# Four row slots with earlier loads, and earlier window-query parts, in a fused attention layer on eight cores

## The edit

Row tiles get four slots: the two of before, and two more in a place that the keys and values take over later; so the first key part on ScalarE that writes there waits until all rows are squared. Rows 0 and 1 keep their planned load time. A later row is planned for loading 10 us ahead of its square in place of 6 us, but not ahead of the last latent product; rows 2 and 3 wait for that product, rows from 4 on for the square of the row four before. The planned times of `q_win_high` and `q_win_low`, after the end of each `qs` product, go from 1 and 2.8 us to 0.5 and 1.5 us, so they come ahead of some other parts in the orders of ScalarE and VectorE.

```diff
-ROW_SLOTS = 2
+ROW_SLOTS, ROW_FIRST_SLOTS = 4, 2
...
-    "qs": [(1, "q_win_high"), (2.8, "q_win_low")],
+    "qs": [(0.5, "q_win_high"), (1.5, "q_win_low")],
...
-ROW_FIRST, ROW_EVERY = 53.0, 3.9
+ROW_FIRST, ROW_EVERY, ROW_LEAD = 53.0, 3.9, 10.0
...
     for r in range(NT - SLOTS):
         time = ROW_FIRST + ROW_EVERY * r
-        add(time - 6, "load_row", r)
+        add(time - 6 if r < ROW_FIRST_SLOTS else max(time - ROW_LEAD, end["lat", NT - 1] + 0.8 + 0.4 * (r - ROW_FIRST_SLOTS)), "load_row", r)
         add(time, "row_square", r)
...
+            [("keys_and_values", [P, 8, D], F32), ("rows_more", [P, ROW_SLOTS - ROW_FIRST_SLOTS, D], F32)],
...
-        x_sq, rows, ol_hi, ol_lo = overlay([("x_sq", [P, SQ_SLOTS, KT, P], F32)], [("rows", [P, ROW_SLOTS, D], F32)],
+        x_sq, rows, ol_hi, ol_lo = overlay([("x_sq", [P, SQ_SLOTS, KT, P], F32)], [("rows", [P, ROW_FIRST_SLOTS, D], F32)],
...
+        def row_slot(r):
+
+            i = r % ROW_SLOTS
+            return rows[:, i, :] if i < ROW_FIRST_SLOTS else rows_more[:, i - ROW_FIRST_SLOTS, :]
...
             def load_row(r):
                 if r >= ROW_SLOTS:
                     sp.wait_ge(row_squared, r - ROW_SLOTS + 1)
+                elif r >= ROW_FIRST_SLOTS:
+                    sp.wait_ge(*banks.full(("lat", NT - 1)))
                 else:
                     sp.wait_ge(x_summed, SLOTS)
-                sp.dma_start(rows[:, r % ROW_SLOTS, :], a["x_rows"][r]).then_inc(row_here[r % ROW_SLOTS], 16)
+                sp.dma_start(row_slot(r), a["x_rows"][r]).then_inc(row_here[r % ROW_SLOTS], 16)
...
             def row_square(r):
                 act.wait_ge(row_here[r % ROW_SLOTS], 16 * (r // ROW_SLOTS + 1))
-                row, t = rows[:, r % ROW_SLOTS, :], TILES[SLOTS + r]
+                row, t = row_slot(r), TILES[SLOTS + r]
...
             def kp_high(b):
                 act.wait_ge(*banks.full(("kp", b)))
+                if b == 0:
+                    act.wait_ge(row_squared, NT - SLOTS)
```

More of the change, by code:

```diff
@@ L400, in layer @@
         (x_lo, x_raw, x_hi, w_lat, q_win, kw_hi, kw_lo, vw_hi, vw_lo, _, w_end_raw, x_own, e_tok, ht_hi, ht_lo, w_end_lo,
-         w_end_hi, k_hi, k_lo, v_lo, v_hi, k_rot, k_rot_lo) = overlay(
+         w_end_hi, _, rows_more, k_hi, k_lo, v_lo, v_hi, k_rot, k_rot_lo) = overlay(
             [("x_lo", [P, X_SLOTS, KT, P], F32R)],
```

## The program it belongs to

```python
u = rms_norm(h, pre_norm)
cq, ckv, kr, g_mla, q_s, k_s, v_s, g_swa = split(u @ w_in)
o_mla = mla_attention(cq, ckv, kr, ...) * silu(g_mla)     # block-causal, 4 heads
o_swa = swa_attention(q_s, k_s, v_s, sinks, rel_bias) * silu(g_swa)   # window of 128, 8 heads
y = concat([o_mla, o_swa]) @ w_out
h = h + rms_norm(y, post_norm)
e = rms_norm(p @ ple_proj, ple_norm)
h = h + sigmoid(h @ ple_gate) * e
```

## Baseline

| | before |
|---|---|
| time, median of 3 | 245.19 us |
| the profiled execution's own time | 244.82 us |
| its span, slowest core (core 2) | 243.0 us |
| spans of cores 0 to 7 | 238.6, 242.9, 243.0, 241.9, 240.1, 237.3, 240.5, 239.0 us |
| granted clock of cores 0 to 7 | 0.993, 0.992, 0.972, 0.986, 0.979, 0.998, 0.991, 0.979 |
| TensorE busy | 226.5 us (93%) |
| VectorE busy | 174.8 us (72%) |
| ScalarE busy | 156.4 us (64%) |
| row loads, 512 KB each | 12, median 5.5 us from issue to landing |
| weight loads into the ring, 512 KB each | 29, median 5.5 us |

### One profiled run, no edit

One profiled execution on the slowest core, in us unless ns is written; L12 is line 12 of the kernel. 1 busy time (PEld: TensorE's weight loads), 2 busy tenths in 40 slices (PEclk: granted clock), 3 DMA queues, 4 the chain that ended last, 5 costly groups with the idle time before them and its releaser, 6 DMA issues.

```text
span 243.0 us, 3988 instructions; the slowest of 8 cores (237.3 to 243.0 us)
## 1 busy us (share of the span) xinstructions
PE 226.5 (93%) x1432; PEld 207.0 (85%) x1432; DVE 174.8 (72%) x289; ACT 156.4 (64%) x339; POOL 48.8 (20%) x76
## 2 busy tenths in 40 slices
PE   6799999969999966999978999999999999999994
PEld 6699999969989965899967978898889888888883
DVE  0276599347598956766999997788775868799444
ACT  3667759269899486479894577575777553576121
POOL 5001100000239064932652000000000003140000
PEclk9799999988999996799999999999999999999999
DMA  5999699992555959474200970000271377581013
GB/s 116 296 337 280 106 340 276 354 322 90 178 220 180 319 188 321 121 183 162 90 0 0 197 282 0 3 0 1 86 303 45 104 233 225 140 301 40 0 58 117
DMA packets 17100, 40.20 MB, mean 165 GB/s; under 512 B 1936, under 2 KB 7968, under 8 KB 17076
## 3 DMA queue, kind: packets, MB, share of 16 engines
q1 hardware_dynamic: 16312, 39.00, 50.3%
q10 hardware_dynamic: 576, 0.79, 1.2%
q0 software_dynamic: 192, 0.14, 0.4%
HBM read 38.49 MB, written 1.44 MB: 164 GB/s over the span
## 4 chain that ended last, share of the span: by engine, by line
PE 73%; DVE 9%; DMA 9%; issue 5%; ACT 3%; SPq 0%; DVEq 0%
PE bank L1394 17%; PE bank L1395 17%; PE bank L1396 17%; PE bank L1418 8%; DMA x_raw<-in_xt 6%; PE bank L1431 4%; PE bank L1571 4%; DMA xs_raw<-in_xt 3%; PE bank L1496 2%; PE bank L1560 2%; PE bank L1559 2%; DVE w_lo L1055 1%; DVE bank L1256 1%; DVE wt_lo L1055 1%; DVE k_lo L1055 1%
## 5 line engine op out<-in xcount | busy, mean ns | idle before, releaser
L1394 PE MATMUL bank<-u_hi,w_hi 128*128 128x256 f32 (+1 forms) x128 | 39.8, 311 | 1.0 <-DVE w_lo L1055 1.0
L1395 PE MATMUL bank<-u_lo,w_hi 128*128 128x256 f32 (+1 forms) x128 | 39.2, 306 | 0.0
L1396 PE MATMUL bank<-u_hi,w_lo 128*128 128x256 f32 (+1 forms) x128 | 39.0, 305 | 0.0
L1394 PEld LDWEIGHTS bank<-u_hi,w_hi 128*128 128x128 f32 x128 | 25.5, 200 | 2.4 <-DVE w_lo L1055 1.5
L809 ACT ACTIVATE w_hi<-w_raw 128x1024 fp32r<-128x1024 f32 x26 | 27.0, 1051 | 0.0
L1055 DVE TENSOR_TENSOR w_lo<-w_raw,w_hi 128x1024 fp32r<-128x1024 f32 x20 | 26.5, 1336 | 0.6 <-ACT w_hi L809 0.5
L1395 PEld LDWEIGHTS bank<-u_lo,w_hi 128*128 128x128 f32 x128 | 25.4, 199 | 0.8
L1396 PEld LDWEIGHTS bank<-u_hi,w_lo 128*128 128x128 f32 x128 | 25.3, 198 | 0.9
L1431 PE MATMUL bank<-w_lat,x_hi 128*128 128x384 f32 x64 | 20.6, 381 | 2.2 <-DVE x_lo L1055 2.2
L809 ACT ACTIVATE wt_hi<-bank 128x512 fp32r<-128x512 f32 x18 | 10.6, 595 | 11.6 <-PE bank L1571 11.6
L1055 DVE TENSOR_TENSOR wt_lo<-bank,wt_hi 128x512 fp32r<-128x512 f32 x18 | 12.4, 689 | 5.1 <-ACT wt_hi L809 4.8
(11 more groups left out here) (258 smaller groups left out, 676.6 us busy)
## 6 DMA issues: line engine op xcount, KB each, us to landing
w_raw<-in_w_tiles SPq DMA_DIRECT2D x29, 512.0 KB, 5.5
x_raw<-in_xt SPq DMA_DIRECT2D x12, 512.0 KB, 8.2
rows<-in_x_rows SPq DMA_DIRECT2D x12, 512.0 KB, 5.5
xs_raw<-in_xt SPq DMA_DIRECT2D x3, 512.0 KB, 9.7
w_more_raw<-in_w_tiles SPq DMA_DIRECT2D x3, 512.0 KB, 4.5
w_spare_raw<-in_w_tiles SPq DMA_DIRECT2D x2, 512.0 KB, 3.3
x_own<-in_x_own SPq DMA_DIRECT2D x1, 1024.0 KB, 6.6
w_end_raw<-in_w_tiles SPq DMA_DIRECT2D x2, 512.0 KB, 6.3
```

Of the source, the lines that this page charges most:

```text
L1394: nc.tensor.matmul(out, w_h, v_h, start=(first and i == 0), stop=False)
L1395: nc.tensor.matmul(out, w_h, v_l, start=False, stop=False)
L1396: ins = nc.tensor.matmul(out, w_l, v_h, start=False, stop=(last and i == len(triples) - 1))
```

## Forecast, written ahead of the run

TensorE (93% busy) was taken to bound the kernel nearly throughout, except ahead of the first window scores. From 4.3 us, less a tenth to a third, it took 3 to 5 us: 245.2 - 3.9 = 241.3 us, range 238.3 to 244.4.

## Timing with the edit

The kernel now needs 1.3% less time.

| | before | changed |
|---|---|---|
| time, median | 245.12 us (4 runs) | 242.56 us (241.52 to 245.33, 4 runs) |
| ratio | | 0.9865, 95% interval 0.9822 to 0.9909 |
| ratio, compared again on another chip | | 0.9926, 0.9862 to 0.9989 |
| the profiled execution's own time | 244.82 us | 243.09 us |
| its span, slowest core | 243.0 us (core 2) | 241.2 us (core 0) |

The kernel is faster: by 1.35%, or 3.3 us, in the first comparison, and by 0.7% in the second.

A forecast was written before the change was run, and what follows sets the result against it.

The forecast's parts named there:

- The copies of the local queries queue behind a row square that waits for its tile: Ahead of the first window scores: ScalarE waits 3.41 us for a row tile, TensorE idles 4.28 us; four slots end this.
- The query parts no longer wait behind a weight part; the stop goes.: Ahead of the first window scores: low query parts expected ready when gs 0 ends, removing core 2's 4.28 us stop.
- The clock stays up.: After that stop: no clock fall expected; before, it cost about 3.3 us on core 2 and 1.7 us on core 1.
- The slowest core is then one like core 1, so the gain starts from its 4.3 us.: Stop plus clock loss: core 1's 2.64 + 1.7 = 4.3 us counts, not core 2's 7.6 us.
- a tenth to a third is given back between 120 and 130 us: Between 120 and 130 us: earlier TensorE meets nearly full VectorE, giving back part of the gain; 3 to 5 us left.
- The strongest way to the other side: Around 90 to 100 us: earlier row loads delay weight tiles, TensorE stops before v 0, clock falls; 246 us, no separate chance.
- The added wait of the first key part for all squares: At ScalarE's first key part: should cost nothing if those parts come behind the last square in the list.

## Review

### Why the prediction came out, and which of its steps did not

The time forecast was 241.3 us (238.3 to 244.4), faster by 3.9 us; measured 242.56 us, faster by 3.3 us in the first comparison and by 0.7% in a second one.

**What makes the kernel faster is, in the main, the order of parts on VectorE.** Before, the low part of the last query tile stood behind the latent scaling of the second block (1.1 us, after 0.3 to 0.8 us of waiting for its factors) and the low part of v's weights (1.7 us). So it was on all 8 cores; VectorE on core 2 before:

```profile
87.60 1.79 DVE L1055 TENSOR_TENSOR q_win<-bank,q_win 64x256 fp32r<-64x256 f32 x4 [2.70 <-ACT q_win L809]
...
89.73 1.09 DVE L1202 TENSOR_TENSOR latent<-latent,inv_c 128x512 f32<-128x512 f32 x1 [0.35 <-POOL inv_c L707]
...
90.75 1.74 DVE L1055 TENSOR_TENSOR w_lo<-w_raw,w_hi 128x1024 fp32r<-128x1024 f32 x1
...
92.52 0.88 DVE L1055 TENSOR_TENSOR q_win<-bank,q_win 64x256 fp32r<-64x256 f32 x2
```

TensorE stopped 2.0 to 4.3 us ahead of the first window scores, and on 7 of 8 cores ran at half clock afterwards. With the planned times of the query parts alone moved, the stretch behind the stop fell from 12.2 to 10.2 us on the mean of 8 cores, and from TensorE's first k product to the first latent score the kernel took 61.5 us (61.9 in a second profile) in place of 64.2. With the four slots alone it took 63.6 us there, with both 61.2. The times point the same way more weakly: 0.9957 of the time before for the order alone (0.9916 to 0.9998), 1.0013 for the slots alone (0.9966 to 1.0059).

- *The copies of the local queries queue behind a row square that waits for its tile; with four slots they no longer do.* This is the step that failed, as the main cause. The wait was real and the slots removed it: 0 to 5.2 us between 80 and 135 us on a core before, none on any core after. But with the slots alone TensorE still stopped 2.0 to 3.0 us on every core and half clock still cost 1.9 us a core against 2.1. The prediction read the longest wait of ScalarE on one core, and took it for the stop's cause; core 5 of the same trace has no wait for rows at all there and stops 2.7 us. With ten of the twelve row loads left out, so that nothing waits for a row, the stop was still 1.6 to 2.0 us, of a mean of 3.3 before, though the way from the first k product to the first latent score fell as much as with the order alone (64.2 to 61.4 us). So the row loads do count, for some 1.5 us of stop, but four slots won back only 0.6 of it: ScalarE's waits for rows went (1.8 us a core in the 20 us ahead of the first window score), and its waits for weight tiles rose, from 0.7 to 2.0 us.
- *The query parts no longer wait behind a weight part; the stop goes.* Half right. The latent scaling went behind them, but v's weight part did not. TensorE's stops in this part fell from 3.4 to 1.7 us a core, not to 0: 0.8 us ahead of the first window scores, and 1.0 us that is new, ahead of `gs 0`, the gate product that TensorE takes just before those scores, since a query part now stands ahead of that product's weight part. With v's weight part put behind the queries too, the first of the two was gone on all 8 cores.
- *The clock stays up.* Right on 7 of 8 cores, and the larger half of the gain: half clock in these two stretches costs 0.2 us a core against 2.1, all of it on core 4.
- *The slowest core is then one like core 1, so the gain starts from its 4.3 us.* The slowest core in the profile after is again the one that enters this part last (at 77.9 us; core 1 before at 77.6). But it still stops 2.5 us in two pieces. From the copy of the k product to the first latent score it takes 54.5 us where core 1 took 56.4: 2.0 us less, about half of what was forecast for such a core.
- *From 4.3 us, a tenth to a third is given back between 120 and 130 us, where VectorE is busy 9.69 of 10 us.* Wrong. The sum is off as well: a tenth to a third off 4.3 us leaves 2.9 to 3.9 us, not 3 to 5, and the forecast took the upper end. From the transposes of v to the first latent score the kernel takes 27.2 to 27.3 us a core before, and the same after on 7 of 8 cores. VectorE's busy stretch lies behind TensorE's transposes and moved with them, whole. What was given back came another way: on one core of eight the clock fell in this stretch, which cost 1.5 us there and 0.2 on the mean. Several errors met: the gain ahead of the transposes was 3.3 us and not 4.3, and nearly nothing was given back. That the measured 3.3 us lies near the forecast of 3.9 is in part luck.
- *The strongest way to the other side: rows loaded earlier make weight tiles late, TensorE stops before v 0 and the clock falls all the same.* The late weight tiles came, most of the price did not. ScalarE waited 0.3 to 2.6 us for v's weight tile on 5 of 8 cores after, and nowhere more than 0.1 us before or with the order alone. This lengthened the stop ahead of the first window scores to 1.2, 1.2 and 2.4 us on three cores, where it is otherwise 0 to 0.4; none came ahead of `v 0`. The stop ahead of `gs 0` comes with the order and not with the loads: it is 1.7 to 2.0 us with the order alone, two slots and the old loads, and 0.3 us with the four slots and the earlier loads alone. After these stops the clock fell on one core only.
- The added wait of the first key part for all squares cost nothing that shows, as expected: the stretch that holds it did not grow on the 7 cores whose clock stayed up.

The clock falls of the changed kernel in the late stretch can be seen on core 3, busy time by stretch, every engine (the last three numbers are granted clock, share of the transfer engines and GB/s):

```profile
110.00:115.00 5.00, 5.00 (x44) 5.00 (x44) 4.84 (x9) 4.58 (x15) 1.04 (x1) 1.00 0.01 3
115.00:120.00 5.00, 3.42 (x22) 2.79 (x21) 4.81 (x10) 3.52 (x7) 4.39 (x6) 0.87 0.00 0
120.00:125.00 5.00, 4.43 (x30) 4.19 (x29) 3.03 (x7) 2.12 (x4) 0.38 (x1) 0.79 0.02 2
```

The same fall stands on one core in the second profile of the change and in both of the order alone, on two with v's weight parts behind the queries, and on none in the three kernels with the old order.

The Trainium skill, in "TensorE: Matmul & The Clock Gate", section "Architectural detail: the array is 16× 32×32, not 1× 128×128", says that ScalarE and VectorE take their queues strictly in order. The traces agree: in the run with the order alone VectorE stood 2.92 us before a query part, with the 1.23 us weight part that TensorE waited for right behind it and its inputs present.

What stays open is how much time the slots add to the order. From TensorE's first k product to the first latent score it is 0.3 to 0.7 us; the ratios 0.9865 and 0.9926 for the whole and 0.9957 for the order alone overlap once both comparisons of the whole are taken. The time is that of the slowest of eight cores, and the cores reach this part at 70.1 to 81.7 us in the profiles taken, which can hide differences of half a microsecond. Why the weight tiles come later with four slots was not tried by itself; that one more row load now stands ahead of them in the list fits it.

### What to carry to other kernels

When TensorE's stop is labelled "issue", look for the last write to its operand, and read the producing engine's list backwards from there: everything in it that TensorE does not need yet counts, also where that engine is never seen to wait. Check the cause on all cores before taking it, since the longest wait of the slowest core may be chance. Parts whose inputs arrive at uncertain times (loads, another engine's factors) belong behind those that the matrix engine needs next, and an early part moved ahead of another becomes a stop of its own if its own input is late.

### What the runs showed of the hardware

A stop costs a second time through the clock, and its length alone does not say when. Single stops of 2.0 to 4.3 us ahead of the first window scores were followed by half clock (granted 0.50, the lower of the two levels, 1.2 GHz) on 7 of 8 cores before, at 1.7 or 3.4 us; a stop of 2.0 us (core 7) had it and one of 2.7 us (core 5) had not. On the mean of 8 cores, kernels that stop 2.9 to 3.4 us here lose 1.9 to 2.1 us to the clock, kernels that stop 1.1 to 2.2 us, in one piece or two, lose 0.2 to 0.6 us. On a single core the sum of the stops does not say it either: with the change, core 7 stopped 2.7 us in two pieces and lost nothing, core 4 stopped 1.9 us in one and lost 1.7 us; with ten row loads left out, a single stop of 1.6 us (core 6) had half clock behind it. Whether the splitting helps by itself was not tried.

A VectorE instruction with two operands in SBUF and a GpSimd instruction hold one another up, and the one that starts second pays. The low part of a 128x1024 weight tile takes 1.23 us where it starts first (core 3 with the order alone, at 88.93), and GpSimd's `inv_c`, begun 0.17 us behind it, takes 1.93 us, against 1.01 us on core 2 with the slots alone. There GpSimd's rotary product was under way when the low part began (at 90.48), and the low part takes 1.74 us. GpSimd's next product, `k_swap`, starts beside it and takes 1.71 us, against 0.72 us on core 2 with the order alone. GpSimd on core 3 with the order alone:

```profile
89.10 1.93 POOL L707 TENSOR_TENSOR inv_c<-mean_c_eps,minus_half 128x4 f32<-128x4 f32 x1
```

and on core 2 with the slots alone:

```profile
88.41 1.01 POOL L715 TENSOR_TENSOR inv_c<-mean_c_eps,minus_half 128x4 f32<-128x4 f32 x1
...
90.09 1.05 POOL L762 TENSOR_TENSOR latent<-k_norm,key_rotary 128x256 f32<-128x256 f32 x1
91.10 1.71 POOL L764 TENSOR_TENSOR k_swap<-k_norm,key_rotary 128x256 f32<-128x256 f32 x1
```

The latent scaling takes 0.69 us with no GpSimd instruction beside it and 1.10 us there. The Trainium skill, in "SBUF — State Buffer", section "SBUF: two separate sides", says that such a VectorE instruction and a GpSimd one that reads SBUF contend for a shared pair of ports, and that the one that starts first keeps it for its whole instruction. The traces agree: in the eight profiles 106 low parts of 128x1024 weight tiles began ahead of the GpSimd instruction beside them, and none took more than 1.23 us. So a part that moves in VectorE's list also changes length with what GpSimd does at that time; here 1.74 us became 1.46 us.
